# Forgetting attention over eight cores: the decay between key chunks applied to the sum O in PSUM instead of inside the exponentials

### Which function is being tuned?

```python
def forgetting_attention(q, k, v, log_f):
    # q, k, v: (B, H, S, Dh) = (4, 8, 8192, 64); log_f: (B, H, S) float32
    c = jnp.cumsum(log_f, axis=-1)
    def one_block(i):                       # 128 queries
        ...
        logits = jnp.einsum("bhqd,bhkd->bhqk", qb, k, preferred_element_type=jnp.float32) * scale
        logits = logits + cb[..., :, None] - c[..., None, :]      # sum_{s<j<=t} log f_j
        logits = jnp.where(causal, logits, -jnp.inf)
        p = jax.nn.softmax(logits, axis=-1).astype(v.dtype)
        return jnp.einsum("bhqk,bhkd->bhqd", p, v)
```

### What was edited?

The exponentials of old chunks lose their bias operand, and the table `tb_`, the running sums `ek` and the unit `bias` go. A new small activation `gk` of 128x8 per key chunk holds exp of the chunk's total log-forget for each head. Behind the value matmuls of every old chunk c below 2j VectorE multiplies all of O (128x260, in PSUM, in place) by the head's `gk` of chunk c+1; behind chunk 2j stays the product with `fac`. The value matmuls of the next chunk wait for that product. The modelled cost of an exponential goes from 1.1 to 1.03 us.

```diff
         P.add("act", ("wex", i), 0.25, [("cum", i), ("km",)] + [("vev", i - 2, tb) for tb in range(4)] + [("v65", i - 2)], bank=b)
-        P.add("dve", ("ek", i), 0.15, [("cum", i), ("wex", i), ("ek", i - 1), ("al", j - 1)], bank=b)
+        P.add("act", ("gk", i), 0.25, [("cum", i), ("wex", i)], bank=b)
+        P.add("dve", ("ek", i), 0.15, [("cum", i), ("gk", i), ("al", j - 1)], bank=b)
         P.add("dve", ("v65", i), 0.15, [("wex", i), ("stv", j - 1, 1)])
...
-                ca, cb, xa, xb = 2 * 0.108 + SWITCH, 2 * 0.108 + SWITCH, 1.1, 1.1
+                ca, cb, xa, xb = 2 * 0.108 + SWITCH, 2 * 0.108 + SWITCH, 1.03, 1.03
...
-            wait = [("bias", j)] if not diag else []
+            wait = []
...
-                P.add("pe", ("pd", g), cost, [("mask", g), ("vd", hp), ("sc", hp)], stream="A", c=c, diag=diag, hp=hp, g=g)
+                P.add("pe", ("pd", g), cost, [("mask", g), ("vd", hp), ("sc", hp, 2 * j)], stream="A", c=c, diag=diag, hp=hp, g=g)
...
-                src = [("kv", un_)] + ([("on", hp - 1)] if c == 0 else [])
+                src = [("kv", un_), ("on", hp - 1) if c == 0 else ("sc", hp, c - 1)]
                 P.add("pe", ("pa", g), cost / 2, [("ea", g), *src], stream="A", c=c, un=un_, hp=hp, g=g)
                 P.add("pe", ("pb", g), cost / 2, [("eb", g)], stream="A", c=c, un=un_, hp=hp, g=g)
-                if c == 2 * j:
-                    P.add("dve", ("sc", hp), 0.45, [("pb", g), ("fac", j)], j=j, h=h, g=g)
+                P.add("dve", ("sc", hp, c), 0.45, [("pb", g), ("fac", j) if c == 2 * j else ("gk", c + 1)], j=j, h=h, g=g)
...
-            P.add("dve", ("bias", j), 0.2, [("ek", 2 * j)] + ([("eb", head_v[(j - 2, NH - 1)])] if j > 1 else []), free=head_v[(j - 2, NH - 1)] if j > 1 else None)
...
-    ek = tile("ek", [128, NCH, NH], F32)
-    tb_ = [tile(f"tb{i}", [128, NCH - 1, NH], F32) for i in range(2)]
+    gk = tile("gk", [128, NCH, NH], F32)
...
+                e.wait_ge(*on("sc", u.hp, u.c - 1))
...
                 if not u.diag:
-                    e.wait_ge(*on("bias", u.j))
-                    act(u, p[:, o:o + 2, :], pbig[:, o:o + 2, :], AF.Exp, bias=tb_[u.j % 2][:, u.c, u.h:u.h + 1])
+                    act(u, p[:, o:o + 2, :], pbig[:, o:o + 2, :], AF.Exp)
...
+            elif kind == "gk":
+                i, = idx
+                e.wait_ge(*on("cum", i))
+                act(u, gk[:, i, :], fb(u.group)[:, 0:8], AF.Exp, scale=-1.0)
...
             elif kind == "ek":
                 i, = idx
                 e.wait_ge(*on("cum", i))
-                e.wait_ge(*on("wex", i))
-                if i == 0:
-                    eng.tensor_copy(out=ek[:, 0, :], in_=fb(u.group)[:, 0:8]).then_inc(s, 1)
-                else:
-                    e.wait_ge(*on("ek", i - 1))
-                    if i % 2:
-                        e.wait_ge(*on("al", i // 2 - 1))
-                        eng.tensor_copy(out=tot[:], in_=fb(u.group)[:, 0:8])
-                    TT(eng, ek[:, i, :], fb(u.group)[:, 0:8], ek[:, i - 1, :], ALU.add).then_inc(s, 1)
+                e.wait_ge(*on("gk", i))
+                e.wait_ge(*on("al", i // 2 - 1))
+                eng.tensor_copy(out=tot[:], in_=fb(u.group)[:, 0:8]).then_inc(s, 1)
...
-            elif kind == "bias":
-                j, = idx
-                e.wait_ge(*on("ek", 2 * j))
-                if u.free is not None:
-                    e.wait_ge(*on("eb", u.free))
-                TT(eng, tb_[j % 2][:, 0:2 * j + 1, :], ek[:, 0:2 * j + 1, :], ek[:, 2 * j, :].unsqueeze(1).to_broadcast([128, 2 * j + 1, NH]), ALU.subtract).then_inc(s, 1)
...
             elif kind == "sc":
-                hp, = idx
+                hp, c = idx
                 e.wait_ge(*on("pb", u.g))
-                e.wait_ge(*on("fac", u.j))
-                TT(eng, O[:, :, 0:65], O[:, :, 0:65], fac[:, u.j, :, u.h].unsqueeze(2).to_broadcast([128, 4, 65]), ALU.mult).then_inc(s, 1)
+                if c == 2 * u.j:
+                    e.wait_ge(*on("fac", u.j))
+                    TT(eng, O[:, :, 0:65], O[:, :, 0:65], fac[:, u.j, :, u.h].unsqueeze(2).to_broadcast([128, 4, 65]), ALU.mult).then_inc(s, 1)
+                else:
+                    e.wait_ge(*on("gk", c + 1))
+                    eng.tensor_scalar(out=O[:, :, 0:65], in0=O[:, :, 0:65], scalar1=gk[:, c + 1, u.h:u.h + 1], scalar2=None, op0=ALU.mult).then_inc(s, 1)
```

More of the change, by code:

```diff
@@ L64 @@
            "sums": "nst hst mst xst yst cvs1 cvs2 cum ctr"},
-    "act": {"exp": "ea eb", "squares": "sqx hsq cvsq mq xq yq", "tanh": "ht tg ut cvt", "norm": "nln nex mln mex xln xex yln yex hln hex cmean cvln cvex lgex lgln wex fac"},
-    "dve": {"begun": "init vhg", "normed": "hs hh h2", "drained": "kev vev vdv v65 qev lg lsa lsb lsc ek al bias cstv mev yev aT", "gated": "ug hu ff1 ff2", "conv": "cacc cm2a cm2b cv1 cv2 cv3 cv4",
+    "act": {"exp": "ea eb", "squares": "sqx hsq cvsq mq xq yq", "tanh": "ht tg ut cvt", "norm": "nln nex mln mex xln xex yln yex hln hex cmean cvln cvex lgex lgln wex fac gk"},
+    "dve": {"begun": "init vhg", "normed": "hs hh h2", "drained": "kev vev vdv v65 qev lg lsa lsb lsc ek al cstv mev yev aT", "gated": "ug hu ff1 ff2", "conv": "cacc cm2a cm2b cv1 cv2 cv3 cv4",
             "resid": "res1 res2 fin1 fin2", "attn": "sc rec on", "sums": "ya ys"},
@@ L1248, in tensor @@
                 e.wait_ge(*on("vd", u.hp))
-                e.wait_ge(*on("sc", u.hp))
+                e.wait_ge(*on("sc", u.hp, u.c - 1))
                 for x in range(4):
```

### What does the profiler show before the change?

One profiled execution on the slowest core, in us unless ns is written; L12 is line 12 of the kernel. 1 busy time (PEld: TensorE's weight loads), 2 busy tenths in 40 slices (PEclk: granted clock), 3 DMA queues, 4 the chain that ended last, 5 costly groups with the idle time before them and its releaser, 6 DMA issues.

```text
span 2388.9 us, 55275 instructions; the slowest of 8 cores (2366.1 to 2388.9 us)
## 1 busy us (share of the span) xinstructions
PE 2251.5 (94%) x19712; PEld 1064.0 (45%) x19712; DVE 1032.6 (43%) x1715; ACT 1677.0 (70%) x2001; POOL 579.3 (24%) x741
## 2 busy tenths in 40 slices
PE   5989899999999989999999999999999999999996
PEld 2444444444444434444444444444444444434342
DVE  3535554545445364334224424432442442553633
ACT  3258788878987778778788878878888887322311
POOL 1422323323233331241014013101401310321301
PEclk9999999999999989999999999999999999999998
DMA  9766868577577956776636554564555455363543
GB/s 220 206 157 166 213 157 217 138 192 198 145 201 170 209 142 163 200 157 196 210 106 176 180 169 127 169 205 121 159 177 168 131 174 177 113 216 120 169 140 107
DMA packets 174023, 403.95 MB, mean 169 GB/s; under 512 B 19936, under 2 KB 52192, under 8 KB 173632
## 3 DMA queue, kind: packets, MB, share of 16 engines
q1 hardware_dynamic: 127008, 274.64, 38.8%
q0 software_dynamic: 46752, 125.78, 22.0%
HBM read 364.47 MB, written 77.86 MB: 185 GB/s over the span
## 4 chain that ended last, share of the span: by engine, by line
PE 81%; DMA 5%; issue 5%; ACT 4%; DVE 3%; POOL 1%; SPq 1%; DVEq 0%; ACTq 0%; POOLq 0%
PE pbig L1207 81%; ACT s_pt L1379 2%; DMA s_xs<-xT 2%; DMA s_kv<-kv_s 1%; DMA s_u<-u_s 1%; ACT L1379 1%; DVE s_hT L1185 1%; DVE s_x L1185 1%; SPq L1966 1%; DMA s_wr<-wd_b 1%; DVE s_tmp L1184 0%; ACT s_rstd L1379 0%; DMA s_kq<-kq_s 0%; DMA s_xh<-xh 0%; DMA wd_b<-w_down 0%
## 5 line engine op out<-in xcount | busy, mean ns | idle before, releaser
L1379 ACT ACTIVATE s_pt<-pbig,s_tb 128x1024 bf16<-128x1024 f32 x1024 | 1084.9, 1111 | 201.5 <-PE pbig L1207 199.3
L1207 PE MATMUL pbig<-s_h,s_wr 128*128 128x512 bf16 x2816 | 674.9, 382 | 12.7 <-DVE s_sa L1185 7.6
L1207 PEld LDWEIGHTS pbig<-s_h,s_wr 128*128 128x128 bf16 x2816 | 251.9, 98 | 316.6 <-issue 69.8
L1207 PEld LDWEIGHTS pbig<-s_kv,s_pt 128*128 128x128 bf16 x8192 | 293.2, 98 | 138.5 <-issue 102.9
L1207 PE MATMUL pbig<-s_qr,s_kv 64*128 64x512 bf16 x2048 | 321.7, 386 | 33.8 <-ACT s_pt L1379 30.5
L1207 PE MATMUL pbig<-s_kv,s_pt 128*128 128x65 bf16 x8192 | 334.3, 195 | 0.5 <-DVE s_atok L1184 0.5
L1185 DVE SCALAR_TENSOR_TENSOR s_sa<-s_th,pbig 128x512 f32<-128x512 f32 x176 | 120.7, 686 | 375.3 <-ACT s_th L1379 375.1
L1184 POOL TENSOR_TENSOR s_ssA<-s_ssA,s_sqr 128x512 f32<-128x512 f32 x112 | 151.8, 1355 | 477.1 <-ACT s_sqr L1379 475.2
L1207 PE MATMUL pbig<-s_actA,s_wr 128*128 128x512 bf16 x1024 | 244.8, 380 | 4.6 <-DMA s_wr<-wd_b 4.6
L1379 ACT ACTIVATE s_th<-pbig 128x512 f32<-128x512 f32 (+1 forms) x212 | 126.0, 594 | 161.9 <-PE pbig L1207 159.1
L1207 PEld LDWEIGHTS pbig<-s_qr,s_kv 64*128 64x128 bf16 x2048 | 73.8, 94 | 260.8 <-issue 257.4
(11 more groups left out here) (146 smaller groups left out, 2297.4 us busy)
## 6 DMA issues: line engine op xcount, KB each, us to landing
s_kv<-kv_s SPq DMA_DIRECT2D x288, 258.0 KB, 3.9
s_wr<-wg_b SPq DMA_DIRECT2D x88, 512.0 KB, 4.4
s_wr<-wu_b SPq DMA_DIRECT2D x88, 512.0 KB, 5.3
s_wr<-wd_b SPq DMA_DIRECT2D x128, 352.0 KB, 3.5
s_xs<-xT POOLq DMA_DIRECT2D x44, 512.0 KB, 7.0
s_u<-u_s POOLq DMA_DIRECT2D x32, 540.0 KB, 12.4
s_x<-xT POOLq DMA_DIRECT2D x32, 512.0 KB, 8.4
yT<-s_x SPq DMA_DIRECT2D x28, 512.0 KB, 4.8
```

The source lines that it names most:

```text
L1207: ins = eng.matmul(out, lhsT=lhsT, rhs=rhs, start=start, stop=stop, **kw)
L1379: eng.activation(out=out, in_=in_, func=func, **kw).then_inc(sems[u.sem], 1)
```

### What were the times without the change?

| Engine, core 1 | busy us | share of the span | 600 to 900 us, busy | 1200 to 1500 us, busy | 2100 to 2389 us, busy |
|---|---|---|---|---|---|
| TensorE, matmul | 2251.5 | 94% | 278.73 | 298.16 | 256.08 |
| VectorE | 1032.6 | 43% | 142.33 | 109.63 | 137.69 |
| ScalarE | 1677.0 | 70% | 242.87 | 249.99 | 64.69 |
| GpSimd | 579.3 | 24% | 97.26 | 68.46 | 52.99 |

### Did it help?

Run time went up by 0.65%.

The kernel after took 2403.06 us, median of 12 runs, against 2385.26 us before; the ratio is 1.0065, 95% interval 1.0039 to 1.0091. That is about 15 us slower, where 7 us faster was forecast.

A forecast was written before the change was run, and what follows sets the result against it. TensorE, busy 94% of the span, was taken to bound the kernel. From 2384 us, 15 us fewer waits for exponentials and 8 us more for products and late filler drains gave 2377 us, between 2358 and 2400.

The forecast's parts named there:

- Step 1: Whole kernel: TensorE, busy 94% of the span, sets the end; ScalarE at 70% counts only through what TensorE waits for it.
- Step 2: At 1024 exponentials: 1111 to 1023 ns without bias, 15 us of TensorE's 32.5 us of waits for them to go.
- Step 3: Between value products of successive chunks: 448 more VectorE products on O, 0.44 us each, 8 us showing at 56 heads and late filler drains.
- Step 4: TensorE's other waits: mostly left alone by the change; the program's order puts filler between back-to-back value products; no size for a new order.
- The strongest slower case: At 56 heads: VectorE holds O behind waiting operations, TensorE loses 0.6 us each, 34 us, giving 2403 us; slower had chance 0.25.
- Step 5: TensorE's clock after a wait: the prediction claimed nothing about it and gave it no size.

### Why was the prediction wrong?

**The main cause.** The change is slower, by 15 us in the ratio (1.0065), mainly because of the fixed order of the engines that the planner lays down once it counts a chained product of 0.45 us behind each old chunk. With that order kept, and each product cut to one column of a spare tile for which TensorE does not wait, the kernel still ran at 1.0020, against 0.9952 for the kernel without products in its own order: 16 us. With the same full computation and the product planned at 0.60 us instead, which gives another order, it ran at 0.9978, faster than before the change.

A steadier measure, the mean span of the cores whose granted clock was above 0.970, says the same with other sizes. It is 2382.8 us for the change, 8 to 10 us above the kernel before, 2379.8 us for its order with the one-column stand-ins, 2360.7 us without products in their own order, and 2371.4 us for the change planned at 0.60 us. The order makes 19 of the 22 us between the change and the kernel without products.

What the real products add within this order is known only roughly. The ratios (1.0065 against 1.0020) say 11 us, with an interval of some 7 us either way, but three executions of the kernel after with a lowered clock on two cores carry part of that; the mean core spans say 3 us. In the same order, the load without the wait (445 ns each on a spare tile) lies at 2379.9 us, and the wait with a product of one column (225 ns) at 2379.4 us: neither alone costs anything that shows.

**Step 1: what bounds the kernel, right.** TensorE was said to bound it and only its waits to count. It stays busy for 94% of the span after the change, and with only the bias taken off, 88 us less work on ScalarE moved the end by 8.6 us.

**Step 2: the gain from exponentials without a bias, right in kind and too large.** The exponential went from 1111 to 1021 ns, as forecast. Of the 32.5 us that TensorE waits for exponentials, 15 were expected back. With only the bias taken off, the kernel was 8.6 us faster (0.9964); planned anew, without products, 11 us (0.9952). The Trainium skill, page "ScalarE: Activation LUTs", section "What ACT_TABLE_LOAD costs", states that a pointer operand such as a per-partition bias adds about 93 ns to an activation; the trace agrees, with 90 ns.

**Step 3: the direct cost of the products, close.** The sum had 8 us for waits that show. TensorE's waits for products are 9.0 us, in 10 of 448 places, and up to 2.7 us long where VectorE is busy without a gap (10.0 of 10 us in both stretches from 840 to 860 us). The places were not those of the forecast, some delay at each of 56 heads, so that the two figures lie close is in part luck. The duration was 497 ns and not 0.44 us: the one row in hand was of a product of two tensors, the new one multiplies by a column.

**Step 4: the order, the step that failed.** The prediction took the other waits of TensorE as ones "that the change leaves alone", and said of the planner only that it would put filler behind the products. Its sum had no term for a new order. But the planner lays the whole program down anew, far from the products too, and the order alone was worth 16 us (1.0020 against 0.9952). One place shows how, here on core 7: in this order TensorE arrives at the output projection 11.9 us after the load of the attention's output was issued, the load takes 17.6 us, and TensorE waits 5.85 us at 963 us. Every core has this wait, of 2.4 to 6.8 us, and neither the kernel before nor the one without products has it on any core; planned at 0.60 us, TensorE came to the load after 15.0 us, it had landed after 14.6 us, and the wait is gone. It names no product. All waits together are 115.4 us with the one-column stand-ins in this order and 104.8 us without products, in the mean of the eight cores. The strongest slower case in the prediction came close in time, 2403 us, but by luck: it put 34 us on TensorE waiting for O at the start of 56 heads, and these waits are 9 us in all.

**Step 5: left out, the clock behind a wait.** The granted clock was at 0.81 in the 10 us that hold the 5.85 us gap and at 0.85 in the next 10, and four matmuls behind the gap took 1.86 us instead of 1.03: the lower level of 1.2 GHz. The kernel with this order and one-column stand-ins has a granted clock of 0.979 on both dies, the kernel without products 0.982 and 0.983, and by an estimate from these clocks (2380 x 0.021 - 2360 x 0.0175) this makes 9 us of the 20 us between their spans. The Trainium skill, page "TensorE: Matmul & The Clock Gate", section "What's actually happening", describes the same: idle time puts the array's clock to half, 1.2 instead of 2.4 GHz. The trace agrees, with the matmuls at about half speed behind the gap. So the wait that a row shows is not its whole price.

**Open.** Whether 0.45 us leads to a bad order because it is below the real 0.50 us, or by chance, is not settled. Planned at 0.50 us the change ran at 0.9983, interval 0.9953 to 1.0013, with a late load of its own (5.6 us for the convolution's output). Against understatement as the whole reason speaks that the order stays slow (1.0020) when no real product overruns its place. The late load of the attention's output is one way in which an order costs time and not the only one: with the products added and the bias kept, in yet another order, the kernel ran at 1.0088 without that wait. Which decision of the planner places the projection so close behind its load was not traced.

### What carries over to other kernels?

In a kernel whose engines run one statically planned order, a change of dependencies or costs is two changes: the operation, and a new order everywhere. Before judging the operation, run the new order with the operation made trivial, and the operation in a second order: here one number of the plan turned 15 us slower into 5 us faster. And a forecast of a change by a fraction of a per cent needs a term for the order, which in these runs was worth 16 us by the ratios (1.0020 against 0.9952, without real products) and 11 us by the mean core spans for one and the same computation (2382.8 against 2371.4 us).

### What was not expected of the hardware?

- VectorE's product of 128x260 float32 in PSUM, in place, took 497 ns with a column as the factor and 435 to 437 ns with a broadcast tensor. Cut to one column it still took 225 ns.
- Not all of what waits cost stands in their rows: by an estimate from the granted clocks (0.979 against 0.982 and 0.983), 9 of 20 us between two kernels with nearly the same work were the clock's.
